# Stabiliser rows spread by DMA and masked on GpSimd, and the low-half passes moved last in one down step

## The edit

Per head, the stabiliser row is loaded from a small DRAM tensor into all 128 partitions, and GpSimd adds the causal and the block mask to it once. The two matmuls in `scores` go, `decay` reads the masked rows in SBUF, and some waits are set anew. In the first down block of a chunk, the fourth hidden block's passes are taken in the order high with high, low with high, high with low, and the wait for h_lo stands ahead of the last of these; ahead of the first stands a wait for h_hi.

```diff
+        mneg_dram = nc.dram_tensor("mneg_dram", [MH, T], F32).ap()
...
                 for j in range(4, 8):
                     head_unit(j)
+                pool.wait_ge(mneg_in, 16 * h + 16)
+                prompt = mneg[:, 0:TP].rearrange("p (c t) -> p c t", t=LC)
+                nc.gpsimd.tensor_tensor(prompt, prompt, mats[:, K_CAUS, :].unsqueeze(1).to_broadcast([P, NLC, LC]),
+                                        ALU.add)
+                nc.gpsimd.tensor_tensor(mneg[:, TP:T], mneg[:, TP:T], mats[:, K_BLK, :], ALU.add).then_inc(masked, 1)
...
-            def passes(s, k, kk, b, hi, lo, first, last):
+            def passes(s, k, kk, b, hi, lo, first, last, low_ready=None):
...
-                for w, a in ((w_hi, hi), (w_hi, lo), (w_lo, hi)):
+                order = ((w_hi, hi), (w_hi, lo), (w_lo, hi))
+                for w, a in order if low_ready is None else (order[0], order[2], order[1]):
+                    if low_ready is not None and n == 2:
+                        low_ready()
...
+                            hb = FK * FC * (b0 > B_GATE)
+
+                            def low_ready():
+                                pe.wait_ge(h_done, FK * c + (hb + FK + ONE))
+
                             for k in range(FK):
-                                if j == 0 and o == 0:
-
-                                    pe.wait_ge(h_done, FK * c + (FK * FC * (b0 > B_GATE) + k + 1 + ONE))
-                                r = passes(u % 2, FK * o + k, k, b, h_hi, h_lo, k == 0, k == FK - 1)
+                                tail = j == 0 and o == 0 and k == FK - 1
+                                if tail:
+                                    pe.wait_ge(hsq_done, FK * c + (hb + FK))
+                                elif j == 0 and o == 0:
+                                    pe.wait_ge(h_done, FK * c + (hb + k + 1 + ONE))
+                                r = passes(u % 2, FK * o + k, k, b, h_hi, h_lo, k == 0, k == FK - 1,
+                                           low_ready if tail else None)
...
                     q = slice(LC * c, LC * (c + 1))
-                    mm(psum[:, s, 0:P], head_par[0:MH, H_SEL:H_SEL + P], mneg[0:MH, q], start=True, stop=False)
-                    mm(psum[:, s, 0:P], ident, mats[:, K_CAUS if c < NLC else K_BLK, :], start=False, stop=True)
...
                     dve.wait_ge(e_done, 9 * h + (p + 1))
+                    dve.wait_ge(es_done, 9 * h + (p + 1))
...
             A(wc16[0:MH, :], wc16[0:MH, :], ACT.Exp).then_inc(gates_act, 1)
+            dma(mneg_dram, mneg[0:MH, :]).then_inc(mneg_out, 16)
             dma(t["m_out"], mend[0:MH, :]).then_inc(g_out, 16)
+            act.wait_ge(mneg_out, 16)
             act.wait_ge(gate_rows, GATE_ROWS + 2)
...
                 history(0)
                 history(1)
+                dma(mneg[:, :], mneg_dram[h].unsqueeze(0).to_broadcast([P, T])).then_inc(mneg_in, 16)
...
                 def decay(p):
                     s = p % 2
-                    act.wait_ge(es_done, 9 * h + (p + 1))
-                    A(eM[:, s, :], psum[:, s, 0:P], ACT.Exp, bias=rth[:, SEQ[p], Q_G:Q_G + 1]).then_inc(e_done, 1)
+                    if p == 0:
+                        act.wait_ge(masked, h + 1)
+                    if p >= 2:
+                        act.wait_ge(st_done, 9 * h + (p - 1))
+                    A(eM[:, s, :], mneg[:, LC * SEQ[p]:LC * (SEQ[p] + 1)], ACT.Exp, bias=rth[:, SEQ[p], Q_G:Q_G + 1])\
+                        .then_inc(e_done, 1)

                 def keys(c):
...
+                    p = c if c < NLC - 1 else NLC
+                    z = p % 2
+                    act.wait_ge(es_done, 9 * h + (p + 1))
```

More of the change, by code:

```diff
@@ L299, in build @@
         gact_own = sem("gates_act_own")
+        mneg_out, mneg_in, masked = sem("mneg_out"), sem("mneg_in"), sem("mneg_masked")
         v_turned, v_copied, qss_done = sem("v_turned"), sem("v_copied"), sem("qss_done")
@@ L1827, in keys @@
                         act.wait_ge(c_done, 8 * h + (c - 1))
-                    z = (c if c < NLC - 1 else NLC) % 2
+                    p = c if c < NLC - 1 else NLC
+                    z = p % 2
+                    act.wait_ge(es_done, 9 * h + (p + 1))
                     A(kw[:, s, :], psum[:, z, 2 * P:2 * P + MD], ACT.Copy, scale=rth[:, c, Q_WS:Q_WS + 1])\
```

## The computation

```python
def mlstm_chunk(carry, inp):
    ...
    dmat = b[:, :, None, :] - b[:, None, :, :] + ig[:, None, :, :]
    dmat = jnp.where(causal[None, :, :, None], dmat, -jnp.inf)
    m_t = jnp.maximum(a, jnp.max(dmat, axis=2))
    w_inter = jnp.exp(a - m_t)
    s = jnp.einsum('bthd,bshd->btsh', q, k) * jnp.exp(dmat - m_t[:, :, None, :])
    num = jnp.einsum('btsh,bshe->bthe', s, v) + w_inter[..., None] * jnp.einsum('bhed,bthd->bthe', c_st, q)
    ...

def sq_relu_ffn(x, g, w1, w2):
    h = jax.nn.relu(rmsnorm(x, g) @ w1)
    return (h * h) @ w2
```

## Baseline

| what | value |
| --- | --- |
| median of 3 runs | 2940.21 us (2938.27 to 2942.7) |
| the profiled execution: its time, its span | 2939.81 us, 2938.0 us |
| mean granted clock of TensorE | 0.98 |
| busy: PE, VectorE, ScalarE, GpSimd | 2823.3 us (96%), 1068.2 us (36%), 539.9 us (18%), 807.7 us (27%) |
| chain that ended last: PE, issue, VectorE, GpSimd, ScalarE | 82%, 10%, 4%, 2%, 1% |
| GpSimd's subtraction for a low half (L436), 128 x 1024, mean of 191 | 2412 ns |
| load of a weight unit, 512 KB, issue to landing | 3.6 us |
| row spread (L885) and mask (L886), records of each | 72, 72 |

### Its profile

How to read it: one execution, slowest core, us unless ns; L and a number is a source line. 1 busy time by engine, 2 the same in 40 slices (tenths; PEclk the granted TensorE clock), 3 DMA queues, 4 the chain that set the end, 5 groups by cost and what they waited for, 6 DMA issues and landing times.

```text
span 2938.0 us, 39826 instructions
## 1 busy us (share of the span) xinstructions
PE 2823.3 (96%) x15943; PEld 2723.9 (93%) x15943; DVE 1068.2 (36%) x1476; ACT 539.9 (18%) x937; POOL 807.7 (27%) x576
## 2 busy tenths in 40 slices
PE   7999989999999999998999999999999999999995
PEld 7997769999999999998989898979999999999995
DVE  5127844322222222256545454552522222222225
ACT  3113631100010011031312213141201100100011
POOL 6542002222232222222121211342222222222221
PEclk9999979999999999999999999999999999999997
DMA  6321021111111111122132231432111111111111
GB/s 184 70 57 30 0 76 41 44 43 43 36 43 43 43 43 43 43 101 59 31 93 31 73 66 51 81 113 97 44 43 36 43 43 36 50 43 36 42 44 65
DMA packets 106515, 161.59 MB, mean 55 GB/s; under 512 B 55496, under 2 KB 66760, under 8 KB 105656
## 3 DMA queue, kind: packets, MB, share of 16 engines
q1 hardware_dynamic: 32368, 100.72, 12.2%
q10 hardware_dynamic: 73784, 58.55, 6.9%
q0 software_dynamic: 272, 0.98, 0.1%
HBM read 130.45 MB, written 24.47 MB: 53 GB/s over the span
## 4 chain that ended last, share of the span: by engine, by line
PE 82%; issue 10%; DVE 4%; POOL 2%; ACT 1%; DMA 0%; ACTq 0%; DVEq 0%; POOLq 0%
PE psum L562 73%; PE psum L653 2%; PE psum L776 1%; PE psum L589 1%; POOL w_lo L436 1%; DVE h_lo L1049 1%; DVE mid L1046 1%; PE psum L734 1%; ACT mid L1540 1%; PE psum L752 1%; POOL mid L515 1%; POOL w_hi L433 0%; PE psum L874 0%; DVE mid L1016 0%; DVE low L1509 0%
## 5 line engine op out<-in xcount | busy, mean ns | idle before, releaser
L433 POOL TENSOR_SCALAR w_hi<-w_raw 128x1024 fp32r<-128x1024 f32 x191 | 204.4, 1070 | 1774.5 <-PE psum L562 1564.7
L562 PE MATMUL psum<-a_hi,w_hi 128*128 128x384 f32 x2808 | 655.1, 341 | 37.1 <-DVE a_lo L1004 16.0
L562 PE MATMUL psum<-a_lo,w_hi 128*128 128x384 f32 x2808 | 642.6, 336 | 0.0
L562 PE MATMUL psum<-a_hi,w_lo 128*128 128x384 f32 x2808 | 641.6, 336 | 0.0
L562 PEld LDWEIGHTS psum<-a_hi,w_hi 128*128 128x128 f32 x2808 | 502.1, 190 | 46.0 <-issue 24.1
L562 PEld LDWEIGHTS psum<-a_lo,w_hi 128*128 128x128 f32 x2808 | 504.8, 189 | 0.0
L562 PEld LDWEIGHTS psum<-a_hi,w_lo 128*128 128x128 f32 x2808 | 504.4, 189 | 0.0
L436 POOL TENSOR_TENSOR w_lo<-w_raw,w_hi 128x1024 fp32r<-128x1024 f32 x191 | 460.8, 2412 | 15.9
L1038 DVE TENSOR_TENSOR low<-psum,low 128x1152 f32<-128x1152 f32 x144 | 195.5, 1357 | 646.0 <-PE psum L562 645.9
L562 PE MATMUL psum<-h_hi,w_hi 128*128 128x384 f32 x1536 | 350.4, 335 | 7.9 <-DVE h_lo L1049 7.9
L562 PE MATMUL psum<-h_lo,w_hi 128*128 128x384 f32 x1536 | 348.8, 334 | 0.0
(11 more groups left out here) (219 smaller groups left out, 2362.7 us busy)
## 6 DMA issues: line engine op xcount, KB each, us to landing
w_raw<-in_wall SPq DMA_DIRECT2D x191, 512.0 KB, 3.6
low<-in_x ACTq DMA_DIRECT2D x16, 576.0 KB, 9.1
high<-in_mem_in ACTq DMA_DIRECT2D x32, 257.0 KB, 3.8
out_mem_s<-high ACTq DMA_DIRECT2D x32, 257.0 KB, 3.1
out_x_spill<-low ACTq DMA_DIRECT2D x8, 576.0 KB, 2.7
low<-out_x_spill ACTq DMA_DIRECT2D x8, 576.0 KB, 9.4
out_y<-low ACTq DMA_DIRECT2D x8, 576.0 KB, 2.9
out_mix_spill<-mid ACTq DMA_DIRECT2D x3, 1152.0 KB, 5.3
```

The source lines that it names most:

```text
L433: nc.gpsimd.tensor_scalar(w_hi[:, s, :], w_raw[:, s, :], 1.0, 1.0, ALU.mult, ALU.mult)\
L562: r = mm(psum[:, z + i, 0:TN], w[:, s, k * P:(k + 1) * P], a[:, kk, tok(i)], start=first and n == 0, stop=last and n == 2)
```

## A guess before measuring

The prediction took TensorE, busy for 96% of the span, to bound the kernel where both parts act. It summed 2940.2 - 7.9 (feed-forward wait) - 20 (scores calls) + 1 (store wait) = 2913 us, range 2904 to 2926 us.

## On the chip

The edit saved 1.2% of the run time.

The kernel takes 2904.65 us (median of 4 runs, 2899.98 to 2909.79) against 2939.24 us before (4 runs): a ratio of 0.9882, 95% interval 0.987 to 0.9893, so 34.6 us less. The profiled execution took 2909.79 us (span 2908.0 us); it is the longest of the four, and its mean granted clock, 0.976, is the lowest.

What follows compares the result with a forecast made beforehand.

Steps and rivals of the forecast that it cites:

- both terms of the gain: Feed-forward wait for the low half, 7.9 us off; mLSTM scores calls without row spread and mask, 20 us off.
- TensorE's wait for the low half in the first down block of each chunk is worth 7.9 us: Feed-forward, fourth hidden block: one wait in each of 16 chunks, at most 0.5 us each, the whole 7.9 us taken off.
- Six matmuls on the high half cover the wait: Feed-forward: six matmuls put ahead of the low-half wait take 1.04 us and cover its 0.5 us.
- A scores call gives 0.53 to 0.73 us: mLSTM: 0.73 us from row spread to score matmuls, less perhaps 0.2 us for starting a new group.
- It does so in 32 calls, all but the first of each head: mLSTM: 32 of 36 scores calls gain, 17 to 23 us; first calls still wait for the output gate's eviction.
- The load and the masks are off the path, and 1 us goes to the store: Each head's 0.6 MB spread load and some 3 us GpSimd work cost nothing; ScalarE's small-store wait is charged 1 us.
- the term of 20 us: mLSTM: gain taken for 32 scores calls at 0.53 to 0.73 us, from a range of 17 to 23 us.

## Review

### Why the prediction was right in direction and range, and what was mis-sized

The change gained 34.6 us (2939.24 to 2904.65 us) because TensorE, which bounds the kernel, was rid of 0.83 us in most mLSTM steps and of 0.8 us at each of 16 feed-forward chunks. 2913 us were predicted, with 2904 to 2926 us as the range. The time lies inside its lower edge by 0.65 us, while its four runs differ by 9.8 us, so that it lies inside is in part luck: both terms of the gain came out larger than the sum had them.

- *TensorE's wait for the low half in the first down block of each chunk is worth 7.9 us.* This term was too small: it is 12.6 us. The 0.51 us that are entered for the wait count from the modelled end of the last matmul, not from when the next could have started. From start to start 0.67 us were lost, and 0.14 us more before the pace of 0.52 us for three matmuls was back. With only one pass ahead of the wait, 0.26 us a chunk stayed. The Trainium skill says in "Perfetto Trace Analysis", section "Tensor Engine Instruction (MATMUL, LD_WEIGHTS)", that the end of a matmul in a trace is estimated from its size; the trace fits that, with 0.51 us by ends against 0.67 us by starts for the same wait.
- *Six matmuls on the high half cover the wait.* Right: every distance at the boundary is 0.52 us, and the wait for the low half is gone from the list of TensorE's waits.
- *A scores call gives 0.53 to 0.73 us.* Too small: 0.83 us. The lower figure kept back 0.2 us as the start of a group of matmuls, which the score matmuls would now pay. No run shows these 0.2 us: the score matmuls now start 0.22 us after the transposes ahead of them. The row spread had started 0.31 us after the transposes, and these 0.09 us were gained as well.
- *It does so in 32 calls, all but the first of each head.* Too many: nearer 27. The first call of each head gives nothing, as was said: from the end of the output gate's eviction to the first gated product (VectorE's multiplication of scores and decay) it was 3.3 us before and is 3.3 us after. But in the last head the steps from the fifth on have no piece of projection work, and there VectorE sets the pace. From the fifth gated product to the ninth these steps took 4.90, 6.08, 6.08 and 8.78 us before and 4.90, 6.09, 6.09 and 8.78 us after. The matmul ahead of `numerator` (L916) now waits for VectorE's `gate_out` (L1471) where the two matmuls ran. TensorE and then VectorE in such a step, after:

```profile
1937.17 0.38 PE L907 MATMUL psum<-mats,low 128*128 128x128 f32 x2
1938.12 0.67 PE L916 MATMUL psum<-high,mid 128*128 128x257 f32 x2 [0.57 <-DVE mid L1471]
```

```profile
1936.71 0.75 DVE L1480 SCALAR_TENSOR_TENSOR high<-high,mid,psum 128x514 f32<-128x514 f32 x1
1937.37 0.60 DVE L1471 SCALAR_TENSOR_TENSOR mid<-psum,head_par,low 128x128 f32<-128x128 f32 x2
```

  The two errors nearly cancel: 32 calls at 0.62 us make 20 us, and 27 at 0.83 us make 22.4 us; in the traces the heads lost 22.3 us (270.37 to 248.04 us from the first to the ninth gated product, summed over four heads). That the term of 20 us came so near is luck.
- *The load and the masks are off the path, and 1 us goes to the store.* The first holds: in every head the masks were ready 10 us ahead of the first decay. Of the 1 us only 0.1 us is to be seen: from the last eviction of the first feed-forward block to the first gated product it was 123.3 us before and 123.4 us after.
- *Not foreseen:* 1.4 us came back between the heads. TensorE's granted clock fell to half there four times after and three times before (below). Behind the third head, where it fell only after, the time to the next head's first gated product grew by 2.0 us; behind the first two it shrank by 0.2 and 0.3 us.

That the time in the mLSTM was TensorE's own, and not a shorter chain for the decay, was shown by putting two matmuls of the same shapes back, on constants, with no reader: of the 22.3 us that the heads had lost, 21.6 us came back, and the kernel took 2920.94 us. With the feed-forward part alone it took 2926.53 us, with the stabiliser part alone 2916.90 us, against 2936.34 us before on that chip; the parts add up to 29.2 us by these medians, and to 33.2 us by the traces of before and after (12.6 and 20.6). What is left open is the difference of these two sums; single runs of one kernel lie up to 11 us apart here.

### What to carry to other kernels

Price a wait of TensorE by the starts of the matmuls on either side of it until the usual distance is back, not by the idle time entered for it; and cover it with more work than that entry says. Before counting a removed matmul once per step, look for steps in which another engine's chain sets the pace, since there it buys nothing. A float32 matmul that only moves rows or adds a constant is worth taking off TensorE when it bounds the stage and GpSimd stands idle with time to spare.

### What the runs showed of the hardware

At the start of the projections behind a head, TensorE's granted clock sometimes fell from 2.4 to 1.2 GHz. TensorE's timeline after, behind the third head:

```profile
1827.78 0.76 PE L572 MATMUL psum<-a_hi,w_hi 128*128 128x384 f32 x3 [0.89 <-DVE mid L1471]
1828.38 0.68 PE L572 MATMUL psum<-a_lo,w_hi 128*128 128x384 f32 x3
1828.90 1.05 PE L572 MATMUL psum<-a_hi,w_lo 128*128 128x384 f32 x3
1829.75 1.16 PE L572 MATMUL psum<-a_hi,w_hi 128*128 128x384 f32 x3
1830.71 1.16 PE L572 MATMUL psum<-a_lo,w_hi 128*128 128x384 f32 x3
1831.67 1.05 PE L572 MATMUL psum<-a_hi,w_lo 128*128 128x384 f32 x3
1832.56 0.69 PE L572 MATMUL psum<-a_hi,w_hi 128*128 128x384 f32 x3
```

Groups of three matmuls start 0.96 us apart there instead of 0.52 us. The Trainium skill gives in "TensorE: Matmul & The Clock Gate", section "Wait — 56ns, not 53.3ns?", a distance from start to start of columns over 1.2 GHz in the slow state and columns over 2.4 GHz plus some 2.5 ns in the fast one; an estimate from that page for 384 columns is 0.32 us and 0.16 us, and the trace has 0.32 us (0.96 / 3) and 0.17 us (0.52 / 3).

The granted clock of 1829.3 to 1832.3 us is 0.50 there; in the same place before, 1850 to 1855 us, it is 1.00. The first of the projections' evictions that go into the convolution ended with an instruction that started 31.0 to 31.3 us after the head's last gated product where the clock had fallen, and 29.2 to 29.6 us where it had not. So a fall costs about 1.8 us. It is there behind all of the nine heads of the three profiled kernels without the row spread and mask on TensorE (three heads each), behind two of three where the idle pair of matmuls was put back, and behind one of six in the kernel before and the one with the feed-forward part alone. What TensorE did ahead of a fall were the last steps of a head, with single stops of 0.75, 0.79, 1.46 and 0.89 us. These stops do not explain it by themselves: behind the third head of the kernel before they were 0.75, 0.79, 1.43 and 0.89 us, and the clock stayed at 1.00. The fall is commoner in the traces with the stabiliser part, but with one trace of each kernel, and two falls of three with the pair put back, its cause is not shown.

The clock also fell 44 to 47 us behind a head's last gated product, after a longer stop of TensorE: behind the first two heads before (3.35 us behind the first) and only behind the second after (2.88 us). Between the heads that makes three falls before and four after.
